# A decoder layer with routed experts: router in quarters, third expert product one block late, expert rows added by DMA

## The edit

- The last norm multiplies by ln_ffn when the rows are scaled (one VectorE operation), so GpSimd's multiplication and the per-channel scaling after the transposes go, and the halves are split straight from PSUM. The router's product runs in four quarters of 256 tokens.
- Each block's w3 product has 512 columns at once, in place of two times 256. The product by w2 of a block runs after the w1 and w3 products of the next block; w2 is split in its own block, again for each block of an expert.
- A block's rows are multiplied by their gates when they leave PSUM (the gates of a block come from 16 more one-hot products, right behind the table's), and an indirect DMA adds them into the residual in DRAM. At the end only these sums are read back.

```diff
...
-    y_d = nc.dram_tensor("expert_rows", (2 * SEQ + P, D), F32).ap()
-    x1_d = nc.dram_tensor("x1_rows", (SEQ, D), F32).ap().rearrange("(t p) d -> t p d", p=P)
+    sum_d = nc.dram_tensor("summed_rows", (SEQ + P, D), F32).ap()
+    x1_d = sum_d.rearrange("(t p) d -> t p d", p=P)
...
+            for q in range(4):
+                sp.wait_ge(e_lo, q + 1)
+                load_piece(1, q)
+            with sp.Fori(0, E - 2) as e:
+                for q in range(4):
+                    sp.wait_ge(e_lo, e * 4 + q + 5)
+                    load_piece(e + 2, q)
+                for q in range(4, NQ):
+                    sp.wait_ge(w2_kept, e * 2 + q - 3)
                     load_piece(e + 1, q)
...
-            sp.wait_ge(e_lo, E * NQ)
+            sp.wait_ge(w2_kept, 2 * E)
+            tot = sp.value_load(cum_i[0:1, E - 1:E], min_val=E, max_val=MAXB)
+            sp.wait_ge(y_stored, (tot + 2) * 16)
+            sp.wait_ge(xb_in, (tot + 2) * 16)
             for i in range(NT):
                 sp.dma_start(x1[:, i, :], x1_d[i]).then_inc(x_in[i], 16)
...
-            sp.wait_ge(y_stored, (tot + 1) * 16)
-            for i in range(NT):
-                for c in range(2):
-                    at = c * SEQ + i * P
-                    sp.dma_start(yg_t[i][c], y_d[at:at + P, :]).then_inc(yg_in[i], 16)
...
-            for i in range(NT):
-                pool.wait_ge(h_trans, 2 * NT + MT + i + 1)
-                g.tensor_tensor(hn[:, i, :], hn[:, i, :], gffn, ALU.mult).then_inc(hn_scaled, 1)
+            for h in range(2):
+                cols = slice(h * (D // 2), (h + 1) * (D // 2))
+                pool.dma_start(sum_d[SEQ:, cols], gffn[:, cols]).then_inc(y_stored, 16)
...
+            def add_rows(b, n):
+                pool.wait_ge(y_evac, b + 2)
+                rows_of(1, b, n)
+                g.indirect_dma_start(out=sum_d, out_offset=bass.IndirectOffsetOnAxis(ap=rows[:, 1:2], axis=0),
+                                     in_=yb, in_offset=None, compute_op=ALU.add).then_inc(y_stored, 16)
+            pool.wait_ge(xt_ready, 2)
+            rows_of(0, 2, 1)
+            gather_tokens(rows[:, 0:1])
+            tot = pool.value_load(cum_i[0:1, E - 1:E], min_val=E, max_val=MAXB)
+            with pool.Fori(0, tot - 1) as b:
+                pool.wait_ge(xt_ready, b + 3)
+                rows_of(0, b + 3, b * 2 + 2)
                 gather_tokens(rows[:, 0:1])
-                pool.wait_ge(y_evac, b + 2)
-                rows_of(1, b, b * 2 + 2)
-                g.indirect_dma_start(out=y_d, out_offset=bass.IndirectOffsetOnAxis(ap=rows[:, 1:2], axis=0),
-                                     in_=yb, in_offset=None).then_inc(y_stored, 16)
+                add_rows(b, b * 2 + 3)
+            add_rows(tot - 1, tot * 2)
...
+            def w2_hi_part(e, q, b):
+                act.wait_ge(moe_in[q], (e + 1) * 16)
+                act.wait_ge(y_ready, b + 1)
+                a(eparts[q][0], eraw[q], ACT.Copy).then_inc(w2_hi, 1)
...
+            def y_out(b):
+                act.wait_ge(y_ready, b + 1)
+                act.wait_ge(y_stored, (b + 1) * 16)
+                a(yb.rearrange("p (b n) -> p b n", b=2), psum[:, 2:4, :], ACT.Copy,
+                  scale=gate_of[:, bass.ds(b, 1)]).then_inc(y_evac, 1)
+            def block_act(e, nxt):
                 b = act.snap(blk, min_val=0, max_val=MAXB)
                 act.wait_ge(a_ready, b + 1)
...
                 a(sg, psum[:, 0, :], ACT.Silu).then_inc(sg_done, 1)
                 if nxt is not None:
                     for q in range(2):
                         expert_hi(nxt, q)
...
                 x_hi(b + 2)
                 if nxt is not None:
                     for q in range(2, 4):
                         expert_hi(nxt, q)
...
+                y_out(b)
+                act.wait_ge(ht_ready, b + 1)
+                a(hhTs[0], psum[:, 6, :].rearrange("p (k s) -> p k s", k=KF), ACT.Copy).then_inc(hhT_hi, 1)
+                for q in range(4, NQ):
+                    w2_hi_part(e, q, b)
...
+            y_out(act.snap(blk, min_val=E, max_val=MAXB))
             nc.scalar.preload_act_table_set("natural_log_exp_and_others")
             for i in range(NT):
-                act.wait_ge(moe_added, i + 1)
+                act.wait_ge(x_in[i], 48)
...
-                        norm_scale(JF + i + q, i + q, x1, hn)
+                        dve.wait_ge(rs_done, JF + i + q + 1)
+                        v.scalar_tensor_tensor(hn[:, i + q, :], x1[:, i + q, :], rstd[:, i + q:i + q + 1], gffn,
+                                               ALU.mult, ALU.mult).then_inc(h_made, 1)
                 if i:
                     for q in range(i - 2, i):
-                        norm_parts(JF + q, q, hS, G_FFN)
+                        for z in range(2):
+                            sl = (slice(None), slice(HALF * z, HALF * (z + 1)), slice(q * P, (q + 1) * P))
+                            dve.wait_ge(hi_part, 2 * (JF + q) + z + 1)
+                            v.tensor_tensor(hS[1][sl], psum[:, 4 + 2 * (q % 2) + z, :].rearrange("p (k s) -> p k s", k=HALF),
+                                            hS[0][sl].bitcast(F32), ALU.subtract).then_inc(hT_part, 1)
...
+            gate_cols = gates.unsqueeze(3).broadcast_to(hot)
+            link(v.tensor_tensor(block_gate[:, :, :, 0, :], block_hot, gate_cols, ALU.mult))
+            link(v.tensor_tensor(block_hot, block_hot, gate_cols, ALU.mult))
+            v.tensor_tensor(block_gate[:, :, :, 1, :], block_hot, block_gate[:, :, :, 0, :].bitcast(F32),
+                            ALU.subtract).then_inc(gates_hot, 1)
...
+            def w2_lo_part(e, q, b, keep):
+                dve.wait_ge(w2_hi, b * 2 + (q - 3))
+                dve.wait_ge(moe_in[q], (e + 1) * 16)
+                dve.wait_ge(y_ready, b + 1)
+                v.tensor_tensor(eparts[q][1], eraw[q], eparts[q][0].bitcast(F32), ALU.subtract).then_inc(w2_lo, 1)
+                if not keep:
+                    dve.wait_ge(w2_lo, b * 2 + (q - 3))
+                    dve.sem_inc(w2_kept, 1)
...
                 dve.wait_ge(sg_done, b + 2)
...
+                dve.wait_ge(u_ready, b + 1)
+                v.tensor_tensor(hh, sg, psum[:, 1, :], ALU.mult).then_inc(hh_done, 1)
                 x_lo(b + 2)
...
+                    for q in range(2, 4):
                         expert_lo(nxt, q, b)
+                dve.wait_ge(ht_ready, b + 1)
+                dve.wait_ge(hhT_hi, b + 1)
+                v.tensor_tensor(hhTs[1], psum[:, 6, :].rearrange("p (k s) -> p k s", k=KF),
+                                hhTs[0].bitcast(F32), ALU.subtract).then_inc(hhT_done, 1)
+                for q in range(4, NQ):
+                    w2_lo_part(e, q, b, nxt is None)
...
-                    link(v.scalar_tensor_tensor(x1[:, i, :], yg_t[i][0], r1["w1"][:, i:i + 1], x1[:, i, :],
-                                                ALU.mult, ALU.add))
-                    v.scalar_tensor_tensor(x1[:, i, :], yg_t[i][1], r1["w2"][:, i:i + 1], x1[:, i, :], ALU.mult,
-                                           ALU.add).then_inc(moe_added, 1)
...
-            def router(hf):
-                pe.wait_ge(hT_part, 2 * (JF + HALF * (hf + 1)))
-                product(psum[0:100, hf, :], lambda z, k: rpadS[z][:, k, :],
-                        lambda z, k: hS[z][:, k, hf * BANK:(hf + 1) * BANK], KD).then_inc(rt_pe, 1)
+            def router(q):
+                pe.wait_ge(hT_part, 2 * (JF + 2 * (q + 1)))
+                last = product(psum[0:100, q // 2, (q % 2) * 2 * P:(q % 2 + 1) * 2 * P], lambda z, k: rpadS[z][:, k, :],
+                               lambda z, k: hS[z][:, k, 2 * q * P:2 * (q + 1) * P], KD)
+                if q % 2:
+                    last.then_inc(rt_pe, 1)
...
-            for q in range(NT - 2, NT):
-                norm_transposes(JF + q, hn[:, q, :])
+            norm_transposes(JF + NT - 2, hn[:, NT - 2, :])
             router(1)
+            norm_transposes(JF + NT - 1, hn[:, NT - 1, :])
+            router(2)
+            router(3)
...
+            pe.wait_ge(gates_hot, 1)
+            for c in range(2):
+                for i in range(NT):
+                    last = te.matmul(psum[:, 6, NB:3 * NB], place_hot[:, c, i, :],
+                                     block_gate[:, c, i, :, :].rearrange("p z b -> p (z b)"),
+                                     start=(c == 0 and i == 0), stop=(c == 1 and i == NT - 1))
+            last.then_inc(gates_summed, 1)
+            keep_busy(20)
...
-            def out_part(ks, z, zw, stop=False):
+            def out_product(b):
+                pe.wait_ge(hhT_done, b + 1)
+                pe.wait_ge(w2_lo, b * 2 + 2)
+                pe.wait_ge(y_evac, b + 1)
                 for c in range(2):
-                    for k in ks:
-                        last = te.matmul(psum[:, 2 + c, :], hhTs[z][:, k, :], w2s[zw][:, k, c * BANK:(c + 1) * BANK],
```

(152 more changed lines are left out.)

81 lines of the change are left out of this document (27 added, 54 removed).

## The computation

```python
def hier_moe(h, w_rg, b_rg, w_re, b_re, w_e1, w_e3, w_e2):   # h (1, 1024, 1024); 4 groups of 4 experts, F = 512
    t = h.reshape(-1, D)
    p_g = softmax(t @ w_rg + b_rg)
    onehot_g = one_hot(argmax(p_g), N_GROUPS)
    p_sel = sum(p_g * onehot_g)
    e_sel = einsum('nge,ng->ne', (t @ w_re + b_re).reshape(n_tok, N_GROUPS, EXP_PER_GROUP), onehot_g)
    top_w, top_i = top_k(softmax(e_sel), 2)
    top_w = top_w / sum(top_w)
    # gate: p_sel * top_w for the two chosen experts of the one chosen group, else 0
    for g in range(N_GROUPS):
        a = einsum('nd,edf->nef', t, w_e1[g])
        u = einsum('nd,edf->nef', t, w_e3[g])
        y = y + einsum('nef,efd->nd', silu(a) * u * gate[:, g, :, None], w_e2[g])
    return y

x = x + memory_attention(rmsnorm(x, ln_mem), m, ...)     # ends with the product by w_mo
x = x + hier_moe(rmsnorm(x, ln_ffn), ...)
return rmsnorm(x, ln_final)
```

## The kernel as it stood

| what | value |
|---|---|
| median of 3 runs | 1544.56 us |
| profiled execution, its own time | 1545.97 us |
| span in the profile | 1544.2 us |
| PE (TensorE) busy | 1413.1 us, 92% |
| DVE (VectorE) busy | 749.1 us, 49% |
| ACT (ScalarE) busy | 637.9 us, 41% |
| POOL (GpSimd) busy | 195.0 us, 13% |
| mean granted TensorE clock | 0.961 of full speed |
| high part of a 1 MB weight piece (ACT, L901) | 1904 ns |
| low part of a 1 MB weight piece (DVE, L1421) | 2288 ns |
| evacuation of a block's rows (ACT, L946) | 1.03 us |
| highest DMA rate in a 38.6 us slice | 398 GB/s |

### Profiler output for the unedited kernel

How to read it: one execution, slowest core, us unless ns; L and a number is a source line. 1 busy time by engine, 2 the same in 40 slices (tenths; PEclk the granted TensorE clock), 3 DMA queues, 4 the chain that set the end, 5 groups by cost and what they waited for, 6 DMA issues and landing times.

```text
span 1544.2 us, 21408 instructions
## 1 busy us (share of the span) xinstructions
PE 1413.1 (92%) x8341; PEld 1202.5 (78%) x8342; DVE 749.1 (49%) x842; ACT 637.9 (41%) x955; POOL 195.0 (13%) x281
## 2 busy tenths in 40 slices
PE   5999999899998888999999798979999999999980
PEld 4789998688944447999887568968888888888870
DVE  6545407512155553227312422468564455885557
ACT  6223314311166662127323411334454554875553
POOL 2000022000044430000000000221111111221110
PEclk7999999999999999999999999989999999999995
DMA  4111100111000022214110011275796666997678
GB/s 145 55 55 55 41 15 1 55 55 55 1 1 0 1 90 102 83 55 160 59 40 18 0 41 42 83 288 207 265 342 231 217 217 220 381 398 265 242 274 325
DMA packets 95529, 200.05 MB, mean 130 GB/s; under 512 B 4252, under 2 KB 39192, under 8 KB 95464
## 3 DMA queue, kind: packets, MB, share of 16 engines
q1 hardware_dynamic: 87640, 171.49, 30.8%
q0 software_dynamic: 7824, 27.64, 4.8%
HBM read 173.43 MB, written 25.69 MB: 129 GB/s over the span
## 4 chain that ended last, share of the span: by engine, by line
PE 82%; DVE 7%; issue 4%; ACT 4%; POOL 2%; DMA 1%; SPq 0%; POOLq 0%; DVEq 0%; ACTq 0%
PE psum L1516 14%; PE psum L1517 14%; PE psum L1518 14%; PE psum L1848 9%; PE psum L1839 6%; PE psum L1841 6%; PE psum L1840 6%; PE psum L1767 2%; PE psum L1821 1%; PE psum L1698 1%; PE psum L1699 1%; PE psum L1503 1%; ACT work L863 1%; PE psum L1866 1%; PE psum L1708 1%
## 5 line engine op out<-in xcount | busy, mean ns | idle before, releaser
L1516 PE MATMUL psum<-w_split,act_split 128*128 128x256 f32 x896 | 256.4, 286 | 10.8 <-DVE act_split L1251 5.1
L1517 PE MATMUL psum<-w_split,act_split 128*128 128x256 f32 x896 | 255.4, 285 | 0.0
L1518 PE MATMUL psum<-w_split,act_split 128*128 128x256 f32 x896 | 255.3, 285 | 0.0
L1516 PEld LDWEIGHTS psum<-w_split,act_split 128*128 128x128 f32 x896 | 174.0, 194 | 12.8 <-DVE act_split L1251 5.9
L1839 PE MATMUL psum<-act_split,xT_split 128*128 128x256 f32 (+1 forms) x576 | 183.3, 318 | 0.4 <-DVE xT_split L1429 0.4
L1841 PE MATMUL psum<-act_split,xT_split 128*128 128x256 f32 (+1 forms) x576 | 183.4, 318 | 0.0
L1840 PE MATMUL psum<-act_split,xT_split 128*128 128x256 f32 (+1 forms) x576 | 183.3, 318 | 0.0
L1517 PEld LDWEIGHTS psum<-w_split,act_split 128*128 128x128 f32 x896 | 174.0, 194 | 0.1
L1518 PEld LDWEIGHTS psum<-w_split,act_split 128*128 128x128 f32 x896 | 173.9, 194 | 0.0
L1516 PE MATMUL psum<-act_split,w_split 128*128 128x512 f32 x384 | 151.9, 396 | 9.3 <-DVE w_split L992 9.3
L1517 PE MATMUL psum<-act_split,w_split 128*128 128x512 f32 x384 | 151.3, 394 | 0.0
(11 more groups left out here) (307 smaller groups left out, 2381.3 us busy)
## 6 DMA issues: line engine op xcount, KB each, us to landing
expert_raw_b<-in_w_e SPq DMA_DIRECT2D x64, 1024.0 KB, 8.1
expert_raw_a<-in_w_e SPq DMA_DIRECT2D x32, 1024.0 KB, 5.9
arena<-in_w_in SPq DMA_DIRECT2D x14, 1024.0 KB, 5.2
arena<-in_x SPq DMA_DIRECT2D x16, 512.0 KB, 6.5
arena<-expert_rows SPq DMA_DIRECT2D x16, 512.0 KB, 10.0
arena<-in_w_out SPq DMA_DIRECT2D x4, 1024.0 KB, 5.5
arena<-in_w_mk SPq DMA_DIRECT2D x4, 1024.0 KB, 5.2
arena<-in_w_mv SPq DMA_DIRECT2D x4, 1024.0 KB, 5.2
```

The lines of the kernel that those rows point to most:

```text
L1516: te.matmul(o, lhs(0, k), rhs(0, k), start=(k == 0), stop=False)
L1517: te.matmul(o, lhs(0, k), rhs(1, k), start=False, stop=False)
L1518: last = te.matmul(o, lhs(1, k), rhs(0, k), start=False, stop=(k == n - 1))
```

## On the chip

The kernel needs nearly the same time, 0.28% less.

The changed kernel took 1540.26 us (median of 9 runs, 1535.65 to 1543.12) against 1544.56 us before (9 runs, 1542.34 to 1546.44): ratio 0.9972, 95% interval 0.9959 to 0.9984. It is faster by 4.3 us; 17 had been forecast.

What follows compares the result with a forecast made beforehand. TensorE was taken to bound most of the touched stretch, with three places able to move the end. The terms -9 + 1 - 11 + 3 + 2 - 3 gave -17, for 1527 us, range 1512 to 1543.

Steps and rivals of the forecast that it cites:

- the price of the late product: Expert blocks and end: first block waits about 3 us, loads may cost 2, last third product 8.3 plus 2.5 at lower clock.
- Router and norm: Last output product to router's end: 4 us from the tile chain, 5 from a shorter last product; about 1 given back.
- First gather: Between router and first expert block: the sum held no term for the gather's own length.
- Blocks: Expert blocks: w3 in 24 products of 512 columns takes 5.48 us, not 5.93; 0.45 us a block, 11 us in 24.
- First block: First expert block: it newly waits about 3 us.
- Loads: Where experts of one block follow each other: the loads, 398 GB/s before, may cost 2 us.
- Last block: Last third product: w2's split before it has no other work beside it, 8.3 us, then lower clock, 2.5 more.
- Final part: Final eight tiles: ScalarE's 1.9 us a tile replaces VectorE's 3.7; 14 us gained, net gain 3 after the last product's costs.
- the strongest way to a slower kernel: Every block: w2's load or the adding transfer comes too late, waits of a microsecond or two, 1555 us; slower given 0.08.

## Review

### Why the prediction was right in its direction and four times too high

The forecast was 1527 us, 17 less; the kernel took 1540.26, 4.3 less than 1544.56. The time lies in the forecast range of 1512 to 1543. The main cause of the small gain is that a block's third product, the one by w2, runs one block late. With the blocks alone put back in their old order (w3 in halves, w2 split with the other pieces), and router, gates, adding DMA and final part left as changed, the kernel took 1531.27 us, 9.0 less. So the rest of the change gains 14 us and the late product gives 9 of them back.

The steps that failed are sizes of the sum, above all the price of the late product. It was forecast to give 11 us and to cost 15.8; between the two traces it gave 9 and cost 20.4. The other is the first gather, which stood at nothing in the sum, without a reason, and took 3.8 us more.

- **Router and norm: about right.** 9 us were to be gained and 1 given back before the gather; the stretch from the last residual addition to the gather's issue fell from 45.5 to 38.1 us, 7.4. It was 38.1 or 38.2 in the kernels of all five experiments too.
- **First gather: missed.** The forecast left its length alone. The way from its issue to the first transposes grew from 4.4 to 8.3 us, as the low parts of expert 0's weights are now split as soon as the table stands, and the loads of expert 1 that wait for them begin 1.4 us after the gather, not 2.8. With those loads held back until the gather had landed, it landed in 5.6 us in place of 8.1, but its first transposes came only 1.8 us earlier, as TensorE was still busy with the gate products and the 20 transposes that only keep it busy, at a granted clock of 0.50 to 0.55. The kernel took 1538.16 us, 2.1 less, which is not clear of the noise. In the other 1.2 us that the gather had grown the cause is open.
- **Blocks: right mechanism, a little too large.** Taking w3 at 512 columns was to save 0.45 us in each of 24 blocks, 11 us. It saved 0.38 (18.07 to 17.69): the two row transposes in one piece and the hidden rows' apart take 1.31 us where the forecast kept 1.18. That is 9 us.
- **First block: mis-sized.** A wait of 3 us was forecast for the block that has no third product to cover the way back to its rows. The waits were 2.9 us, as forecast, but the interval to the next block was 18.5 us for 12.3 of work, 6.3 more, as 12 multiplications behind the waits also ran at 0.43 us in place of 0.23. The forecast had a lower clock at the last block and none here. With transposes of the identity put into the idle time the granted clock stayed at 1.00 and the interval was 15.8.
- **Loads: mis-sized.** 2 us were forecast for successive experts of one block, 4.4 were lost, all at one block: a late w3 piece (14.4 us on its way) delayed the request for w2, whose last piece then took 16.8 us to land. TensorE waited 2.6 us, and the granted clock behind that was 0.79 for 8 us. With the rows stored and not added the wait was gone and the kernel took 1534.81 us; with the addition kept and the blocks in their old order it was gone too. It takes both.
- **Last block: right to 1.1 us.** 8.3 us of uncovered work on w2 and 2.5 us of slow clock were forecast, 10.8 in all; the way from the end of the third product before to the end of the last took 15.6 us for 5.9 of work, 9.7 more.
- **Final part: about right.** 14 us were to be gained, 12.7 were: the tiles pass at 1.6 us each in place of 3.7, and the adding transfer takes 5.9 us where the store took 3.4.

Taken together, the forecast had the late product's costs, 3 + 2 + 10.8 = 15.8 us, already above the 11 it was to give; with the last one booked under the end this did not show. They were 6.3 + 4.4 + 9.7 = 20.4 against 9. The misses are then 4.6 us of costs and 2 of gain in the experts, 3.8 in the gather, 1.3 at the end, 0.5 in the router's stretch and the one behind the gather, and 1.0 before the changed code begins: 13.2, the distance from the forecast of -17.2 to the -4.0 between the two traces. Not all of the 11.4 us that the experts lost (20.4 less 9) goes with the order: with the old order and the rest of the change they took 1.9 us more than before, as the first block waited 1.7 us; the cause of that wait was not tested.

That the strongest way to a slower kernel, w2 late in every block, did not come about is seen in the blocks: 21 of the 24 intervals between row transposes are 17.7 us. It came about in one.

### What to carry to other kernels

Before a step is delayed by one turn of a loop, look for the waits that this is to hide. This loop had none of over 0.4 us, so the delay could give only what a wider product gave, 0.38 us in each of 24 turns. (The wider product without the delay gave nothing: blocks of 18.19 us, against 18.07 with the halves.) It cost 16 us once, at the first and the last turn, where nothing covers the other chain. Count both ends, and the lower clock behind them, before the steady state. And when a step is brought forward, look at which loads it triggers, and at what they will collide with.

### What the runs showed of the hardware

- An indirect DMA that adds float32 rows in DRAM cost more here than one that stores them. Alone, 0.5 MB took 5.9 us in place of 3.4 (5.94 in the changed kernel, 3.35 both before and with the addition taken out). The profile's row for the queue (packets, MB, share of the 16 engines), before and after the change:

```profile
q0 software_dynamic: 7824, 27.64, 4.8%
```

```profile
q0 software_dynamic: 7840, 27.64, 7.1%
```

  The same bytes took 2.3% more of the 16 engines' span, 35 us over 24 blocks, 1.5 us each; with the addition taken out the share was 4.8% again. The Trainium skill, DMA: Bandwidth & Descriptors, Rules for kernel authors, says that an accumulating DMA reads its destination and writes it later. The longer transfers agree with that, though the profile's count of bytes read from HBM is the same with rows added and with rows stored, 165.04 MB.
- Two waits of TensorE, 1.5 and 1.4 us long and a little apart, were followed by 8 us at a granted clock of 0.57 in the changed kernel. In the kernel with expert 1's loads held back the same two waits were followed by 1.00, as they were with transposes put into them.
- A gather of 0.5 MB that ran beside two loads of 1 MB took 8.1 us. It took 5.6 with the loads held back, and 4.4 in the kernel before, where they began 2.8 us after it and not 1.4; the loads alone do not explain all of the difference.
